# Norm chains reordered, one output tile in a bank of its own, and unread identity products in TensorE's waits

**Profiler page.** One profiled execution on the slowest core, in us unless ns is written; L12 is line 12 of the kernel. 1 busy time (PEld: TensorE's weight loads), 2 busy tenths in 40 slices (PEclk: granted clock), 3 DMA queues, 4 the chain that ended last, 5 costly groups with the idle time before them and its releaser, 6 DMA issues.

```text
span 2417.3 us, 38338 instructions
## 1 busy us (share of the span) xinstructions
PE 2364.3 (98%) x15544; PEld 2119.1 (88%) x15544; DVE 1756.7 (73%) x2074; ACT 1081.8 (45%) x1134; POOL 245.7 (10%) x265
## 2 busy tenths in 40 slices
PE   6899999999999999999999999999999999999998
PEld 2488899888899999989999999999888888888987
DVE  3378788877788887988977786877776565544564
ACT  4244444444443454444455553444444444444444
POOL 1546233321200000000000000000000000000000
PEclk8999999999999999999999999999999999999999
DMA  9988877978888875555565467886787556555652
GB/s 355 386 268 301 294 269 274 314 266 291 294 303 290 293 267 189 183 198 186 168 210 173 158 229 273 279 300 227 278 304 252 168 185 207 189 191 174 197 188 103
DMA packets 296992, 584.60 MB, mean 242 GB/s; under 512 B 10324, under 2 KB 35412, under 8 KB 295316
## 3 DMA queue, kind: packets, MB, share of 16 engines
q1 hardware_dynamic: 291408, 559.98, 67.9%
q0 software_dynamic: 4144, 22.28, 2.6%
q10 hardware_dynamic: 1300, 0.35, 0.1%
HBM read 569.98 MB, written 12.58 MB: 241 GB/s over the span
## 4 chain that ended last, share of the span: by engine, by line
PE 91%; DVE 5%; DMA 3%; issue 0%; ACT 0%; SPq 0%; DVEq 0%; ACTq 0%
PE gps L311 85%; PE mps L311 4%; DMA pre<-in_w_ada_dram 3%; DVE wlo L973 1%; PE mps L1858 1%; DVE acc L991 1%; DVE t L1557 0%; DVE xz L1098 0%; SPq L340 0%; PE mps L1781 0%; DVE xw L1244 0%; DVE bc L1098 0%; DVE hs L1250 0%; ACT xw L793 0%; DVE xT L1042 0%
## 5 line engine op out<-in xcount | busy, mean ns | idle before, releaser
L558 ACT ACTIVATE whi<-raw 128x1024 fp32r<-128x1024 f32 x800 | 837.2, 1058 | 1068.0 <-PE gps L311 978.9
L973 DVE TENSOR_TENSOR wlo<-raw,whi 128x1024 fp32r<-128x1024 f32 x800 | 1006.0, 1279 | 422.0 <-ACT whi L558 417.6
L311 PE MATMUL gps<-whi,hs 128*128 128x512 f32 (+1 forms) x2816 | 872.8, 388 | 3.3 <-DVE hs L1250 1.9
L311 PEld LDWEIGHTS gps<-whi,hs 128*128 128x128 f32 x2816 | 529.7, 189 | 121.1 <-issue 15.3
L311 PE MATMUL gps<-hs,whi 128*128 128x256 f32 x3072 | 562.4, 286 | 5.4 <-DVE wlo L973 3.6
L311 PE MATMUL gps<-wlo,hs 128*128 128x512 f32 (+1 forms) x1408 | 543.4, 386 | 0.0
L311 PEld LDWEIGHTS gps<-hs,whi 128*128 128x128 f32 x3072 | 481.5, 193 | 14.6 <-issue 9.7
L311 PE MATMUL gps<-ffs,whi 128*128 128x256 f32 (+1 forms) x2064 | 490.7, 321 | 0.1
L311 PE MATMUL gps<-hs,wlo 128*128 128x256 f32 x1536 | 436.0, 284 | 0.0
L311 PE MATMUL gps<-ffs,wlo 128*128 128x256 f32 x1376 | 386.6, 281 | 0.0
L311 PEld LDWEIGHTS gps<-ffs,whi 128*128 128x128 f32 x2064 | 343.7, 191 | 30.8 <-issue 0.2
(11 more groups left out here) (280 smaller groups left out, 1395.5 us busy)
## 6 DMA issues: line engine op xcount, KB each, us to landing
raw<-in_w_ffn_in_dram SPq DMA_DIRECT2D x160, 1024.0 KB
raw<-in_w_ada_dram SPq DMA_DIRECT2D x112, 1024.0 KB
raw<-in_w_in_dram SPq DMA_DIRECT2D x80, 1024.0 KB
raw<-in_w_ffn_out_dram SPq DMA_DIRECT2D x56, 1024.0 KB
pre<-in_w_ada_dram SPq DMA_DIRECT2D x32, 1024.0 KB, 14.3
raw<-in_w_ffn_out_dram SPq DMA_DIRECT2D x40, 768.0 KB
raw<-in_w_b_glu_dram SPq DMA_DIRECT2D x32, 512.0 KB
raw<-in_w_a_proj_dram SPq DMA_DIRECT2D x16, 1024.0 KB
```

The costliest lines, as they stand in the source:

```text
L311: return pe.matmul(out, lhsT, rhs, start=start, stop=stop, skip_group_check=True)
L558: act.activation(whi[:, mpos % SPLIT, h, :], raw[:, pos % RING, h, :], ACT.Copy).then_inc(hi_ready, 1)
L973: ins = dve.tensor_tensor(wlo[:, mpos % SPLIT, h, :], raw[:, pos % RING, h, :], whi[:, mpos % SPLIT, h, :].bitcast(F32), ALU.subtract)
```

**Old kernel.**

| | us |
|---|---|
| median of 3 runs | 2418.75 |
| lowest, highest | 2417.46, 2419.23 |
| the profiled execution | 2418.97 |
| its span | 2417.3 |

**Task.**

```python
def rms_norm(x, g):
    xf = x.astype(jnp.float32)
    y = xf * lax.rsqrt(jnp.mean(xf * xf, axis=-1, keepdims=True) + EPS)
    return (y * g.astype(jnp.float32)).astype(x.dtype)

def modulate(x, g, shift, scale):
    return rms_norm(x, g) * (1 + scale) + shift

def swiglu(h, w_in, w_out):
    a, b = jnp.split(h @ w_in, 2, axis=-1)
    return (jax.nn.silu(a) * b) @ w_out
...
        mods = (c_act @ w_ada[l] + b_ada[l])[:, None, :]
        (sh1, sc1, g1, sh2, sc2, g2, sh3, sc3, g3) = jnp.split(mods, N_ADA, axis=-1)

        h = modulate(x, norm_ffn1[l], sh1, sc1)
        x = x + 0.5 * g1 * swiglu(h, w_ffn1_in[l], w_ffn1_out[l])

        h = modulate(x, norm_mix[l], sh2, sc2)
        proj = h @ w_in[l]
        z, xbc, dt_raw, u, gates = jnp.split(proj, [OFF_XBC, OFF_DT, OFF_U, OFF_GATES], axis=-1)
...
        merged = jax.nn.sigmoid(gate_a) * p_a + jax.nn.sigmoid(gate_b) * p_b
        x = x + g2 * (merged @ w_out[l])

        h = modulate(x, norm_ffn2[l], sh3, sc3)
        x = x + 0.5 * g3 * swiglu(h, w_ffn2_in[l], w_ffn2_out[l])
    return rms_norm(x, norm_final)
```

**Change tried.** Five things are changed.

- Behind the last slab before norms 1 and 2, ScalarE loads the square-root table ahead of the next phase's first copy, and VectorE adds the last output tiles before and between the halves of the next phase's first split (`first_by_half`), where it did the whole split first.
- The last output tile of those phases goes to a bank of its own (`mps[:, 1]`), and VectorE waits for three points of the slab (`most_done` twice, `slab_done`) in place of two.
- The partition sums of the last adaLN chunk (`ada_end`) move from before the sum of squares to behind `spread_deviation`; the gains of features 12 to 15, which need that chunk, are made after the second group of h tiles.
- In the first group after a norm, TensorE does the products with the high part of h as soon as that part is there, and then waits for the low part.
- TensorE runs products of the identity with itself whose output nobody reads: three between the sum of squares and the spread, two and two behind the spread, three in the prologue before the last `total`. One early tile (22) moves ahead to the last quarter but one of the prologue's last chunk.

```diff
--- before
+++ after
@@ -626,7 +626,8 @@
             def last_squares(ph, q):

-                act.activation(tick[:, 1:2], eps[:, :], ACT.Sqrt)
+                if ph.wide:
+                    act.activation(tick[:, 1:2], eps[:, :], ACT.Sqrt)
                 for j in range(4):
@@ -967,12 +969,16 @@
                 dve.wait_ge(sem("vector_step"), chain[0])

+            def lo_half(lap, pos, m, mpos, n):
+                h = slice(2 * n, 2 * n + 2)
+                dve.wait_ge(hi_ready, 2 * m + n + 1)
+                ins = dve.tensor_tensor(wlo[:, mpos % SPLIT, h, :], raw[:, pos % RING, h, :],
+                                        whi[:, mpos % SPLIT, h, :].bitcast(F32), ALU.subtract)
+                ins.then_inc(raw_used if n else first_half_low, 1)
+
             def lo(lap, pos, m, mpos):
-                for n, h in enumerate((slice(0, 2), slice(2, 4))):
-                    dve.wait_ge(hi_ready, 2 * m + n + 1)
-                    ins = dve.tensor_tensor(wlo[:, mpos % SPLIT, h, :], raw[:, pos % RING, h, :],
-                                            whi[:, mpos % SPLIT, h, :].bitcast(F32), ALU.subtract)
-                    ins.then_inc(raw_used if n else first_half_low, 1)
+                lo_half(lap, pos, m, mpos, 0)
+                lo_half(lap, pos, m, mpos, 1)

@@ -1016,6 +1022,12 @@
                 n0, m0 = starts[id(ph)]
                 lo(n0 // RING, s, m0 + s, s)
+
+            def first_by_half(ph):
+                n0, m0 = starts[id(ph)]
+                for n in range(2):
+                    lo_half(n0 // RING, 0, m0, 0, n)
+                    yield

@@ -1099,7 +1111,7 @@
                     ins.then_inc(sem("conv_step") if op < 5 or not part else psum_free(g), 1)

-            def evacuate(ph, i, g, m_end, q):
+            def evacuate(ph, i, g, m_end, q, between_tiles=None):
                 b = g
@@ -1113,7 +1125,7 @@
                     ends = ph.norm is not None and 2 * i + g == 3
                     if ends:
-                        dve.wait_ge(sem("half_done"), ph.norm)
+                        dve.wait_ge(sem("most_done"), 2 * ph.norm - 1)
                     else:
@@ -1122,13 +1134,19 @@
                         t = 8 * i + 4 * g + j
                         if ends and j == 2:
+                            next(between_tiles)
+                            dve.wait_ge(sem("most_done"), 2 * ph.norm)
+                        elif ends and j == 3:
                             dve.wait_ge(slab_done, m_end)
+                        src = mps[:, 1, 0:S] if ends and j == 3 else out[:, j, :]
                         xt = xT[:, bass.ds(t, 1), :].rearrange("p a s -> p (a s)")
-                        ins = dve.scalar_tensor_tensor(out=xt, in0=out[:, j, :], scalar=gate[:, bass.ds(t, 1)],
+                        ins = dve.scalar_tensor_tensor(out=xt, in0=src, scalar=gate[:, bass.ds(t, 1)],
                                                        in1=xt, op0=ALU.mult, op1=ALU.add)
                         if ends and j < 3:
                             ins.then_inc(sem("x_new"), 1)
                     ins.then_inc(psum_free(b), 1)
+                    if ends:
+                        next(between_tiles)
                 elif ph.evac == "conv":
@@ -1201,9 +1219,7 @@
                             if nxt == "loop":
                                 first_two(ph, i, side, between)
-                            elif nxt is not None and ph.norm is not None:
-                                first_slab(nxt, 0)
-                            elif nxt is not None:
+                            elif nxt is not None and ph.norm is None:
                                 first_two(nxt, side=side, between=between)
@@ -1213,8 +1229,10 @@
                             add_kept(ph, 2 * i + 1, 1)
                         elif not ph.wide:
-                            evacuate(ph, i, g, m0 + i * mper + (g + 1) * ph.slabs, r.q + i + 1)
-                    if ph.ada:
+                            ends = ph.norm is not None and 2 * i + g == 3
+                            evacuate(ph, i, g, m0 + i * mper + (g + 1) * ph.slabs, r.q + i + 1,
+                                     first_by_half(nxt) if ends else None)
+                    if ph.ada and not (ph.norm is not None and i == ph.bodies - 1):
                         ada_end(r.c + i * ph.ada + ph.ada - 1)
@@ -1365,11 +1383,15 @@

             def norm(k, following):
-                dve.wait_ge(sem("ada_done"), r.c)
+                def gains_of(features):
+                    scale = slice(16 * (3 * k + 1) + features.start, 16 * (3 * k + 1) + features.stop)
+                    link(dve.tensor_scalar(gm[:, k, features], mods[:, scale], 1.0, None, ALU.add))
+                    link(dve.tensor_tensor(gm[:, k, features], gm[:, k, features], NORMS[k][:, features], ALU.mult))
+
+                dve.wait_ge(sem("ada_done"), r.c - 1)
                 for b in range(2):
                     dve.wait_ge(psum_free(b), r.q)
-                link(dve.tensor_scalar(gm[:, k, :], mods[:, 16 * (3 * k + 1):16 * (3 * k + 2)], 1.0, None, ALU.add))
-                link(dve.tensor_tensor(gm[:, k, :], gm[:, k, :], NORMS[k], ALU.mult))
+                gains_of(slice(0, 12))
                 if k == 1:
@@ -1380,6 +1402,10 @@
                     if t < 3:
                         first_slab(following, t + 1)
+                    if t == 1:
+                        ada_end(r.c - 1)
+                        dve.wait_ge(sem("ada_done"), r.c)
+                        gains_of(slice(12, 16))

...
@@ -1739,14 +1766,17 @@
                         e = 4 * (q - 2) + t - behind
                         if q == 7:
-                            e = (20, 21, -1, -1)[t]
+                            e = (20, 21, 22, -1)[t]
                         if e >= 0:
                             early_tile(e)
+                        if q == 7 and t == 3:
+                            for _ in range(3):
+                                mm(pe, mps[:, 2, 0:P], ident[:, :], ident[:, :], True, True)
                     total(q)
                     if q == 6:
                         early_tile(18)
                         early_tile(19)
-                for e in range(24 - behind, 32):
+                for e in range(25 - behind, 32):
                     early_tile(e)
@@ -1763,6 +1793,11 @@
                     ins.then_inc(sem("sum_squares"), 1)

+            def keep_streaming(count):
+
+                for _ in range(count):
+                    mm(pe, mps[:, 0, 0:P], ident[:, :], ident[:, :], True, True)
+
             def spread_deviation(k):
@@ -1795,7 +1830,19 @@
                     for k in range(ph.chunks[s]):
                         if from_norm:
+                            hi, lo = whi[:, mp % SPLIT, k, 0:width], wlo[:, mp % SPLIT, k, 0:width]
+                            outs = [gps[:, g, 2 * c:2 * c + 2, :].rearrange("p h s -> p (h s)")[:, 0:width]
+                                    for c in range(2)]
+                            pe.wait_ge(sem("h_hi"), NT * (norms[0] - 1) + k0 + k + 1)
+                            for c in range(2):
+                                xh = moving[:, k0 + k, 0, P * c:P * c + P]
+                                mm(pe, outs[c], xh, hi, k0 + k == 0, False)
+                                mm(pe, outs[c], xh, lo, False, False)
                             pe.wait_ge(sem("h_lo"), NT * (norms[0] - 1) + k0 + k + 1)
+                            for c in range(2):
+                                ins = mm(pe, outs[c], moving[:, k0 + k, 1, P * c:P * c + P], hi, False, k0 + k == NT - 1)
+                            yield ins
+                            continue
                         for c in range(2):
@@ -1806,16 +1853,32 @@
                         yield ins

-                def slab_plain(g, s, mp, k0, from_norm):
+                def output(g, j, last):
+                    return mps[:, 1, 0:S] if last and j == 3 else gps[:, g, j, :]
+
+                def begins(k, j, last):
+                    return k == 0 and (j % 2 == 0 or last and j == 3)
+
+                def slab_plain(g, s, mp, k0, from_norm, last):
                     for k in range(ph.chunks[s]):
+                        xh, xl = moving[:, k0 + k, 0, :], moving[:, k0 + k, 1, :]
                         if from_norm:
+                            pe.wait_ge(sem("h_hi"), NT * (norms[0] - 1) + k0 + k + 1)
+                            for j in range(4):
+                                mm(pe, gps[:, g, j, :], whi[:, mp % SPLIT, k, P * j:P * j + P], xh,
+                                   begins(k0 + k, j, False), False)
+                                mm(pe, gps[:, g, j, :], wlo[:, mp % SPLIT, k, P * j:P * j + P], xh, False, False)
                             pe.wait_ge(sem("h_lo"), NT * (norms[0] - 1) + k0 + k + 1)
+                            for j in range(4):
+                                ins = mm(pe, gps[:, g, j, :], whi[:, mp % SPLIT, k, P * j:P * j + P], xl, False,
```

(32 more changed lines are left out.)

**Effect.** New time over old: 0.9972, so close to no change.

| | before, us | changed, us |
|---|---|---|
| median | 2418.71 (8 runs) | 2410.81 (8 runs) |
| lowest, highest | 2417.03, 2419.34 | 2409.78, 2413.25 |
| the profiled execution | 2418.97 | 2410.33 |
| its span | 2417.3 | 2408.6 |

The ratio is 0.9972, 95% interval 0.9963 to 0.9981: 7.9 us faster. In a later job the same changed kernel took 2412.59 us beside 2417.88 us (ratio 0.9976, 0.9967 to 0.9985): 5.3 us faster.

The account below looks back on a forecast made before the run. TensorE, busy 98% of the span, was taken as the bound. Prologue 2.8, norm 1 3.0 and norm 2 1.9 sum to 7.7 us; 7.2 was taken off 2418.75, giving 2411.5 us, range 2408.0 to 2416.0.

Parts of the forecast that it names:

- What TensorE loses in waits and at the low clock is paid in full: Prologue and both norms: TensorE, busy 98% of the span, pays each loss as waiting and again as slow products.
- Moving the one-column adaLN sums off the chain is worth 0.7 us per norm: Norms 1 and 2: putting the modulation's sums behind the spread takes 0.7 us from the chain.
- Starting on the high part of h is worth 0.7 us per norm: First group after norms 1 and 2: starting on the high part of h gains about 0.7 us.
- The identity products hold the clock: All three places: no low clock behind the waits, which lost 3.2 us (prologue), 2.0 (norm 1), some 2.7 (norm 2).
- The dummies (the identity products) may delay the spread by 0.2 us: Norm 1: the dummies ahead of the spread may hold it up by 0.2 us, taken off the gain.
- Norm 1 3.0 us, norm 2 1.9 us: Gains per norm: 3.0 us in norm 1; 1.9 us in norm 2, where VectorE's slab work takes part back.
- The forecast's own terms for norm 1: Norm 1: 2.0 us lost at low clock, 0.7 sums moved, 0.7 earlier start, 0.2 spread delay; stated gain 3.0 us.
- the 1.3 us that it carries over to norm 2: Norm 2: the same 1.3 us as in norm 1, added to some 2.7 us lost at the low clock.
- In the prologue the tile and the dummies add up, as far as VectorE allows: Prologue's end: tile fills the first gap (about 1.4 us), three dummies the second; 2.8 us, not 4.6, because of VectorE.

**Why the prediction was right, and where it was wrong.**

The change made the kernel 7.9 us faster (2418.71 to 2410.81 us, ratio 0.9972, 0.9963 to 0.9981); 2411.5 us was forecast. **The main cause is in the two norms: there the change shortens TensorE's wait and keeps its clock high behind it.** With the edits of the two norms alone (the prologue as before) the kernel took 2413.70 us beside 2417.15 us (ratio 0.9986, 0.9977 to 0.9995), and in one job the whole change was 4.85 us below the kernel that had only the prologue's edits (tile 22 moved, three identity products there). The traces show where it comes from. In norm 1 the first product came 1.4 us earlier and the products behind it, at full clock, brought another 1.8 us, and 0.6 us were given back later; in norm 2 it was 1.3 us and 2.5 us, with 1.2 us given back. In each of the five norms traced with the clock high and all of the norm edits in place, 2.62 to 2.67 us were gained.

The total came out right, its split did not, and that the total fits is in part luck. The prologue's edits alone took 2417.44 us beside 2417.88 us, and 2417.19 beside 2417.15 us in a second job. In a later job the whole change gained 5.3 us in place of 7.9 us. The two parts alone add up to 3.4 to 3.9 us; the rest of the 5.3 us, and more so of the 7.9 us, is not accounted for by the medians.

1. *What TensorE loses in waits and at the low clock is paid in full.* This is the step that failed, for the prologue: the forecast gave it 2.8 us of 7.7, and the medians with its edits alone show 0.4 us and none. At the place itself the time is gained: from the last products ahead of the edits to the first transposes of the gated tile it takes 21.7 us in both traces, where it took 24.8 and 25.0 us in two traces with the old prologue, whose clock was low for 6.8 us, and 23.4 us in a third, low for 3.4 us. So the gain there is 3.1 to 3.3 us or 1.7 us, as the clock happens to fall. In the one pair of traces of the same job, 2.8 us were ahead at 300 us, but 1.5 us of that ahead of the edits, by when the weights landed, and 1.2 us were left near the end. The rest went in the norms, which had their low clock still, 10.2 us long in norm 2 in place of 6.8 us. A low stretch does not begin at a fixed product, so an arrival at another moment can meet more of it. That this is what happens in most executions is not shown, since only the profiled ones have a trace. What the prologue adds when the norms are mended too is open (ratios 0.9976 with it and 0.9986 without, intervals overlapping).

2. *Moving the one-column adaLN sums off the chain is worth 0.7 us per norm.* Right: from the first one-column product to ScalarE's root it was 2.83 us before and is 2.10 us in norm 1. With the sums put back in front, the root came 0.82 us later there, and the one-column products of norm 2 ended 0.89 us later.

3. *Starting on the high part of h is worth 0.7 us per norm.* Twice what it is: with the wait for the low part put back, the first product came 0.35 and 0.38 us later. In norm 1 the difference was made up by the spread, which the forecast left out: its four products ran at the low level before (1.12 us) and take 0.71 us now.

4. *The identity products hold the clock.* Right in the first trace of the change at all three places. With the new order of the norms but without them the clock was low for 6.8 us in norm 1 and 3.4 us in norm 2, and the kernel took 2413.0 us (ratio 0.9984). With them in the old order, or with only the adaLN sums back in front, it was low for 3.4 us in each, and the kernels took 2412.8 and 2413.7 us (0.9982, 0.9984). Over all traces the clock fell in each of the 14 norms that lacked the identity products or the moved adaLN sums, and in one of the eight that had both. So holding the clock takes both, and even then it is not certain: in a second trace of the changed kernel the clock fell in norm 1, and that norm gained 0.10 us in place of 2.66 us. The eleven executions timed there lie in two groups, 2410.4 to 2411.2 us and 2412.6 to 2414.6 us; such a fall, about 2.6 us, could make them, and the trace with the fall belongs to the upper one, but the others have no trace. The Trainium skill, "TensorE: Matmul & The Clock Gate", Part 1, says that the hardware's activity window runs free of the program, so that one kernel shows different numbers of slow products from run to run. The traces agree: over the same norm 1, low for 6.8 us in one execution of the changed kernel and not at all in another.

5. *The dummies (the identity products) may delay the spread by 0.2 us.* At full clock they delay nothing: the reciprocal ends at 836.64 us, the spread starts at 836.69 us, as close as before. At the low level they do: with the adaLN sums back in front, the reciprocal of norm 1 ended at 839.20 us and the spread started at 839.82 us. In the second trace of the changed kernel it was the first product behind the norm that they and the moved sums held, until 840.77 us, with both parts of the h tile ready 1.3 us before.

6. *Norm 1 3.0 us, norm 2 1.9 us.* Measured 2.66 and 2.63 us. The forecast's own terms for norm 1 (2.0 + 0.7 + 0.7 - 0.2) make 3.2 us, and the 1.3 us that it carries over to norm 2 would be 1.2 us: slips of 0.2 and 0.1 us. In norm 2 VectorE takes less back than forecast. TensorE had gained 3.8 us by the eighth h tile and 2.6 us at the end; the wait is seen in the timeline of the changed kernel, where the ninth tile comes late:

```profile
1679.85 0.47 PE L311 MATMUL gps<-whi,hs 128*128 128x512 f32 x1 [0.45 <-ACT hs L781]
```

   In norm 1, 0.4 us were given back at the first transposes of the S5 blocks, which VectorE now makes too late:

```profile
860.12 0.66 PE L2026 MATMUL mps<-ident,blk 128*128 128x128 f32 x4 [0.15 <-DVE blk L1435]
```

7. *In the prologue the tile and the dummies add up, as far as VectorE allows.* They don't add: the stretch described under 1 took 21.7 us with the moved tile alone, 21.4 us with the identity products alone and 21.7 us with both, each with the clock high. With the tile moved, TensorE then waits 0.96 us for VectorE's h tiles, as the forecast said it would; without it, the tile fills that wait.

The first two of the five changes (the root's table and the last output tiles ahead of the split, the last tile in a bank of its own) were not undone by any run. In the traces TensorE reaches the one-column sums of both norms with no gain of its own from them (3.64 us ahead in norm 1, 3.63 us at 300 us); what the moved sums would have met without them is open.

**What to carry to other kernels.**

Add up a fall of the clock as a chance, not as a fixed toll: the same norm of one kernel cost 2.6 us more in one execution than in another, so a gain ahead of such a place can shrink behind it, and one trace does not price it. When two traces are laid over each other, read them just ahead of the edited place too: 1.5 of the 2.8 us seen behind the prologue were there before it. Fill a wait with work that is needed first (a tile, sums moved off the chain) and with unread products only for the rest, and count how long these are at the low clock, since they then stand in front of the product that waited. Where two things fill the same wait, try each alone before counting both.

**What the runs showed that was not expected.**

- Apart from the one that the end of the execution cuts off, the stretches of low clock were 3.4, 6.8 or 10.2 us long in every trace, and they do not begin at a fixed product: in norm 2 of one execution it began at 1669.0 us, inside the one-column sums, in others behind the spread.
- A stretch at 0.50 of 3.4 us that begins at 1064 to 1070 us, in a part that the change leaves alone, is in nine of the eleven traces. It costs nothing: in the two without it, TensorE's next wait, for VectorE's `tab`, is 2.4 us in place of 0.9 or 1.0 us, and the products behind it are as far ahead as before. The 0.3 us that the changed kernel loses between the norms is in all six traces with the new order of the norms and in none with the old one; what makes it is open.
- The prologue's part, 2.8 us ahead in its second trace at 300 us, is not seen in the median of 10 or 11 executions. The spread of the kernel before (2413.98 to 2421.67 us) is as large as the whole effect.
- In one execution the same products ran 1.9% faster than in the others for 110 us (1906 to 2017 us) at a granted clock of 1.00, worth 2.1 us: a quarter of the whole effect. What made it is open.
